# Paired sums in every norm, more down sums by accumulating DMA, and the first x tiles from two queues, in an eight-core streaming encoder step

**Profiler page.** One profiled execution on the slowest core, in us unless ns is written; L12 is line 12 of the kernel. 1 busy time (PEld: TensorE's weight loads), 2 busy tenths in 40 slices (PEclk: granted clock), 3 DMA queues, 4 the chain that ended last, 5 costly groups with the idle time before them and its releaser, 6 DMA issues.

```text
span 3413.2 us, 59445 instructions; the slowest of 8 cores (3400.1 to 3413.2 us)
## 1 busy us (share of the span) xinstructions
PE 3328.2 (98%) x20508; PEld 1866.4 (55%) x20508; DVE 2211.0 (65%) x4003; ACT 1345.9 (39%) x2388; POOL 319.0 (9%) x550
## 2 busy tenths in 40 slices
PE   7999999999999999999999999989999999999998
PEld 3555555555555565555555555544555555555554
DVE  3233665666766652383223998999899998998325
ACT  2111475656775641161112512543426325236113
POOL 0000000000000000000000000001111111111000
PEclk9999999999999999999999999999999999999999
DMA  8333467566445553443343555646675565555644
GB/s 188 58 61 60 85 123 137 102 108 118 81 85 102 97 93 71 75 86 59 64 75 62 100 90 92 119 70 120 117 128 105 89 115 97 102 100 104 120 75 99
DMA packets 96790, 326.88 MB, mean 96 GB/s; under 512 B 13936, under 2 KB 36976, under 8 KB 86256
## 3 DMA queue, kind: packets, MB, share of 16 engines
q0 software_dynamic: 78624, 302.45, 51.0%
q1 hardware_dynamic: 17872, 20.63, 2.0%
HBM read 580.92 MB, written 10.46 MB: 173 GB/s over the span
## 4 chain that ended last, share of the span: by engine, by line
PE 89%; DVE 4%; issue 3%; DMA 2%; ACT 2%; DVEq 0%; ACTq 0%; POOL 0%; SPq 0%; POOLq 0%
PE ps L477 86%; PE ps L700 2%; DMA WS<-win 1%; DMA GU<-wgu 1%; DVE xres L586 1%; DVE xres L584 1%; DVE xbf L605 0%; ACT arena L345 0%; ACT L345 0%; DMA xres<-x 0%; DVE arena L884 0%; PE ps L787 0%; PE ps L754 0%; DVE xres L638 0%; DVE HB L622 0%
## 5 line engine op out<-in xcount | busy, mean ns | idle before, releaser
L477 PE MATMUL ps<-xbf,GU 128*128 128x392 bf16 (+2 forms) x10240 | 1853.2, 340 | 36.0 <-ACT xbf L345 16.3
L477 PEld LDWEIGHTS ps<-xbf,GU 128*128 128x128 bf16 x10240 | 998.6, 98 | 829.8 <-issue 52.5
L477 PE MATMUL ps<-HB,DN 128*128 128x392 bf16 (+2 forms) x5120 | 929.7, 339 | 7.1 <-DVE HB L622 6.7
L345 ACT ACTIVATE SG<-ps 128x448 f32<-128x448 f32 (+2 forms) x640 | 327.9, 516 | 1424.2 <-PE ps L477 1318.3
L622 DVE TENSOR_TENSOR HB<-SG,ps 128x448 bf16<-128x448 f32 (+2 forms) x640 | 373.1, 585 | 641.6 <-PE ps L477 605.2
L477 PEld LDWEIGHTS ps<-HB,DN 128*128 128x128 bf16 x5120 | 497.6, 98 | 403.4 <-issue 14.4
L884 DVE SCALAR_TENSOR_TENSOR arena<-arena,vecs_sb 128x384 f32<-128x384 f32 (+1 forms) x1200 | 700.3, 639 | 7.3 <-DVE arena L884 0.5
L638 DVE SCALAR_TENSOR_TENSOR xres<-ps,xres 128x392 f32<-128x392 f32 (+2 forms) x560 | 329.7, 589 | 304.3 <-PE ps L477 299.5
L477 PE MATMUL ps<-xbf,WS 128*128 128x384 bf16 (+4 forms) x2304 | 370.3, 311 | 10.2 <-DMA WS<-win 4.5
L490 POOL DMA_DIRECT2D GU<-wgu x256 | 137.5, 537 | 2208.9 <-PE ps L477 2045.6
L477 PEld LDWEIGHTS ps<-xbf,WS 128*128 128x128 bf16 x2304 | 189.8, 98 | 160.8 <-issue 17.7
(11 more groups left out here) (98 smaller groups left out, 1496.2 us busy)
## 6 DMA issues: line engine op xcount, KB each, us to landing
GU<-wgu POOLq DMA_DIRECT2D x256, 512.0 KB, 6.5
DN<-wdn POOLq DMA_DIRECT2D x128, 512.0 KB, 9.1
WS<-win POOLq DMA_DIRECT2D x40, 1024.0 KB, 10.0
WS<-wp POOLq DMA_DIRECT2D x30, 1024.0 KB, 9.3
WS<-wout POOLq DMA_DIRECT2D x10, 1024.0 KB, 8.6
xres<-arena POOLq DMA_DIRECT2D x32, 224.0 KB, 3.1
xres<-arena POOLq DMA_DIRECT2D x32, 196.0 KB, 3.0
xres<-x SPq DMA_DIRECT2D x4, 896.0 KB, 20.3
```

What stands on the lines that cost most here:

```text
L345: return lambda e: e.activation(out(), in_(), func, **kw)
L477: ins = e.matmul(out(), l(), r(), start=(first and i == 0), stop=(last and i == npair - 1))
```

**Starting point.**

| what | us |
|---|---|
| median of 3 runs (lowest, highest) | 3417.2 (3415.25, 3921.69) |
| profiled execution, its own time | 3414.75 |
| its span on the slowest core (8 cores 3400.1 to 3413.2) | 3413.2 |
| TensorE busy, share of the span | 3328.2, 98% |
| VectorE busy | 2211.0, 65% |
| ScalarE busy | 1345.9, 39% |
| GpSimd busy | 319.0, 9% |

**Reference program.**

```python
def layer_norm(x, g, b):
    mu = jnp.mean(xf, -1, keepdims=True)
    var = jnp.mean(jnp.square(xf - mu), -1, keepdims=True)
    return ((xf - mu) * lax.rsqrt(var + LN_EPS) * g + b)
def swiglu(x, w_gate, w_up, w_down):
    return (jax.nn.silu(x @ w_gate) * (x @ w_up)) @ w_down
# conv_mixer: u = a * sigmoid(gate); y = silu(layer_norm(depthwise_conv(u) + b)); y @ w_pw2 + b_pw2
for i in range(2):
    x = layer_norm(ALPHA * x + 0.5 * swiglu(x, first ffn of i), ...)
    m = hgrn2_mixer(x) if i == 0 else conv_mixer(x)
    x = layer_norm(ALPHA * x + m, ...)
    x = layer_norm(ALPHA * x + 0.5 * swiglu(x, second ffn of i), ...)
```

**Modification.** The norms add chunk c to chunk c+2 (two chunks in one VectorE instruction of twice the width) where they added c to c+1, and nearly all norms get the modes "p" and "q". In all, the square of two chunks is one ScalarE instruction. The down sums of pass 0,1 of B go through staging for four chunks of eight, those of 1,0 of B and 1,1 of A for all eight (before: four of eight in the last two). The halves of the first two x tiles come from the queues of SyncE and ScalarE, and the load of the second gate-and-up tile no longer waits for x. The pool of hidden tiles shrinks from 9728 to 9408 columns. A path of convolution taps on TensorE that no tile used is taken out. Priorities ("pen") of the scheduler are set anew in many places; lines that change only these are left out below.

```diff
-LNM = {"F1A": "pqxe", "F1B": "p", "HA": "pxe", "F2A": "pqxe", "HB": "pqxe", "F3A": "px", "F2B": "pqxe", "LA": "p", "CA": "pxe", "F3B": "dx", "LB": "e", "CB": "pxe", "F4A": "pqx", "F4B": "pqe"}
-NH = 19
+LNM = {"F1A": "pqxe", "F1B": "px", "HA": "pqxe", "F2A": "pqxe", "HB": "pqxe", "F3A": "pqx", "F2B": "pqx", "LA": "pqx", "CA": "pqxe", "F3B": "pqxe", "LB": "pqe", "CB": "pqxe", "F4A": "pqx", "F4B": "pqe"}
+HCOLS = 9408
 LATE_H = 1
 STAIR = {3: [[(0, 0), (1, 0), (0, 1), (1, 1)], [(2, 0), (2, 1)], [(0, 2), (1, 2), (2, 2)]],
          2: [[(0, 0), (1, 0)], [(0, 1), (1, 1)], [(2, 0), (2, 1)]]}
-VIA = (0, 2, 4, 6)
+V2B, V3B, V4A = (0, 2, 4, 6), (0, 1, 2, 3, 4, 5, 6, 7), (0, 1, 2, 3, 4, 5, 6, 7)
...
-        HB = sb("HB", [128, NH * 512], BF16)
-        SG = sb("SG", [128, 2, 512], F32)
-        ZQ = [sb(f"ZQ{i}", [128, 2, 512], BF16) for i in range(2)]
-        VR = [sb(f"VR{i}", [128, 512], F32) for i in range(1)]
+        HB = sb("HB", [128, HCOLS], BF16)
+        SG = sb("SG", [128, 2, WZ], F32)
+        ZQ = [sb(f"ZQ{i}", [128, 2, WZ], F32) for i in range(2)]
+        VR = [sb(f"VR{i}", [128, WZ], F32) for i in range(1)]
...
-        P_hB = Pool("hb", [HB[:, WB * i:WB * (i + 1)] for i in range(NH * 512 // WB)])
-        P_hA = Pool("ha", [HB[:, WA * i:WA * (i + 1)] for i in range(NH * 512 // WA)])
+        P_hB = Pool("hb", [HB[:, WB * i:WB * (i + 1)] for i in range(HCOLS // WB)])
+        P_hA = Pool("ha", [HB[:, WA * i:WA * (i + 1)] for i in range(HCOLS // WA)])
...
-        def sp_dma(semkey, fn, rd=(), wr=(), byt=0, after=()):
-            rec("sp", 0.2, fn, rd=rd, wr=wr, sem=semkey, byt=byt, after=after)
+        def sp_dma(semkey, fn, rd=(), wr=(), byt=0, after=(), eng="sp"):
+            rec(eng, 0.2 if eng == "sp" else 0.6, fn, rd=rd, wr=wr, sem=semkey, byt=byt, after=after)
 
         RX0 = {0: R("x0"), 1: R("x1")}
 
         def load_x(i, after=()):
             t0, n = FT[i]
             for c0 in (0, 4):
-                sp_dma(f"ix{i}_{c0}", lambda e, c0=c0: e.dma_start(out=xres[:, c0:c0 + 4, t0:t0 + n], in_=xin[i][:, c0:c0 + 4]), wr=xr_r(t0, n, range(c0, c0 + 4)) + ([RX0[i]] if i in RX0 and c0 == 4 else []), byt=2048.0 * n, after=after)
+                sp_dma(f"ix{i}_{c0}", lambda e, c0=c0: e.dma_start(out=xres[:, c0:c0 + 4, t0:t0 + n], in_=xin[i][:, c0:c0 + 4]), wr=xr_r(t0, n, range(c0, c0 + 4)) + ([RX0[i]] if i in RX0 and c0 == 4 else []), byt=2048.0 * n, after=after, eng="act" if i < 2 and c0 else "sp")
...
             nest = Buf(P_nest)
-            lsq = []
-            zf = lambda z: z.v[:].rearrange("p a b -> p (a b)").bitcast(F32)[:, :n]
             b1, b2, va = Buf(P_bg), Buf(P_bg), Buf(P_vr)
             allw = [] if "e" in mode else [r.lw for c0 in range(0, 8, 2) for r in zs(c0)[1] if r.lw is not None]
             allw = allw + list(hold_to)
+            flat = lambda z: z.v[:].rearrange("p a b -> p (a b)")
+            zf = lambda z: flat(z)[:, :2 * n].rearrange("p (a b) -> p a b", b=n)
+            zh = lambda z: flat(z).bitcast(BF16)[:, :2 * n].rearrange("p (a b) -> p a b", b=n)
+            two = lambda c0: zb[:, c0:c0 + 2, t0:t0 + n]
+            row = lambda b, c0, c1: mm(lambda: b.v[:, :n], [(lambda: ones[:], lambda c=c: zb[:, c, t0:t0 + n]) for c in (c0, c0 + 1)], b,
+                                       zb_r(t0, n, range(c0, c0 + 2)) + [Rones, nest], n, first=c1 == 0, last=c1 == 6)
+            prev = sq = None
             for c0 in range(0, 8, 2):
                 zap, zr = zs(c0)
                 zq = Buf(P_zq)
+                half = c0 % 4 == 2
                 if "p" in mode:
-                    V(lambda e, c0=c0, zap=zap: e.tensor_tensor(zb[:, c0, t0:t0 + n], zap()[:, 0, :], zap()[:, 1, :], ALU.add), rd=zr + [nest], wr=zb_r(t0, n, [c0]), n=n, pen=0.200, after=allw)
-                elif "d" in mode:
-                    V(lambda e, c0=c0, zap=zap: e.tensor_copy(zb[:, c0:c0 + 2, t0:t0 + n], zap()), rd=zr + [nest], wr=zb_r(t0, n, range(c0, c0 + 2)), n=2 * n, k=2, pen=0.200, after=allw)
+                    if half:
+                        V(lambda e, c0=c0, a=prev[0], zap=zap: e.tensor_tensor(two(c0 - 2), a(), zap(), ALU.add), rd=prev[1] + zr + [nest], wr=zb_r(t0, n, range(c0 - 2, c0)), n=2 * n, pen=0.200, after=allw)
+                        row(b1, c0 - 2, 0 if c0 == 2 else 6)
                 else:
-                    A(lambda c0=c0: zb[:, c0:c0 + 2, t0:t0 + n], zap, AF.Copy, rd=zr + [nest], wr=zb_r(t0, n, range(c0, c0 + 2)), n=2 * n, pen=0.300, after=allw)
+                    if "d" in mode:
+                        V(lambda e, c0=c0, zap=zap: e.tensor_copy(two(c0), zap()), rd=zr + [nest], wr=zb_r(t0, n, range(c0, c0 + 2)), n=2 * n, k=2, pen=0.000, after=allw)
+                    else:
+                        A(lambda c0=c0: two(c0), zap, AF.Copy, rd=zr + [nest], wr=zb_r(t0, n, range(c0, c0 + 2)), n=2 * n, pen=0.300, after=allw)
+                    row(b1, c0, c0)
                 if "q" in mode:
-                    zq2 = Buf(P_zq)
-                    sq = []
-                    for x, z in ((0, zq), (1, zq2)):
-                        sq.append(A(lambda z=z: zf(z), lambda zap=zap, x=x: zap()[:, x, :], AF.Square, rd=zr + [nest], wr=[z], n=n, pen=0.250, after=allw + lsq))
-                        lsq = sq[-1:]
-                    V(lambda e, c0=c0, zq=zq, zq2=zq2: e.tensor_tensor(zb[:, c0 + 1, t0:t0 + n], zf(zq), zf(zq2), ALU.add), rd=[zq, zq2, nest], wr=zb_r(t0, n, [c0 + 1]), n=n, pen=0.200)
+                    sq = A(lambda zq=zq: zf(zq), lambda zap=zap: zap(), AF.Square, rd=zr + [nest], wr=[zq], n=2 * n, pen=0.300, after=allw + ([] if sq is None else [sq]))
+                    if half:
+                        V(lambda e, c0=c0, zp=prev[2], zq=zq: e.tensor_tensor(two(c0), zf(zp), zf(zq), ALU.add), rd=[prev[2], zq, nest], wr=zb_r(t0, n, range(c0, c0 + 2)), n=2 * n, pen=0.200)
+                        row(b2, c0, 0 if c0 == 2 else 6)
                 else:
-                    A(lambda zq=zq: zq.v[:, :, :n], lambda zap=zap: zap(), AF.Square, rd=zr + [nest], wr=[zq], n=2 * n, pen=0.050, after=allw)
-                cs = (c0,) if "p" in mode else (c0, c0 + 1)
-                mm(lambda: b1.v[:, :n], [(lambda: ones[:], lambda c=c: zb[:, c, t0:t0 + n]) for c in cs], b1,
-                   zb_r(t0, n, cs) + [Rones, nest], n, first=c0 == 0, last=c0 == 6)
-                if "q" in mode:
-                    mm(lambda: b2.v[:, :n], [(lambda: ones[:], lambda c0=c0: zb[:, c0 + 1, t0:t0 + n])], b2,
-                       zb_r(t0, n, [c0 + 1]) + [Rones, nest], n, first=c0 == 0, last=c0 == 6)
-                else:
-                    mm(lambda: b2.v[:, :n], [(lambda: ones[:], lambda c=c, zq=zq: zq.v[:, c, :n]) for c in (0, 1)], b2,
+                    A(lambda zq=zq: zh(zq), lambda zap=zap: zap(), AF.Square, rd=zr + [nest], wr=[zq], n=2 * n, pen=0.300, after=allw)
+                    mm(lambda: b2.v[:, :n], [(lambda: ones[:], lambda c=c, zq=zq: zh(zq)[:, c, :]) for c in (0, 1)], b2,
                        [zq, Rones, nest], n, first=c0 == 0, last=c0 == 6)
+                prev = (zap, zr, zq)
...
-                    gus.append(load(P_gu, w_gu[l, s, j], 1048576, lambda v: v[:].rearrange("p a k c -> p (a k c)"), rd=[RX0[j - 1]] if first and j in (1, 2) else ()))
+                    gus.append(load(P_gu, w_gu[l, s, j], 1048576, lambda v: v[:].rearrange("p a k c -> p (a k c)"), rd=[RX0[0]] if first and j == 2 else ()))
...
         ffn_pass(1, 0, FT_A, GR_A, 3, modes=LNM["F3A"])
-        ffn_pass(0, 1, FT_B, GR_B, 2, modes=LNM["F2B"])
         V(lambda e: e.tensor_scalar(e3[:, 0:8], vecs[:, BGO:BGO + 8], 0.5, None, ALU.mult), [Rvec], [Re3, Rhl], 8)
         V(lambda e: e.memset(fz[:, 0:1], 0.0), [], [Rar], 1)
         V(lambda e: e.memset(halo[:], 0.0), [Rar], RH, 240)
         sp_dma("icc", lambda e: e.dma_start(out=U_s[:, :, :, 0:30], in_=cc_in), rd=[Rar], wr=RUs, byt=245760)
+        ffn_pass(0, 1, FT_B, GR_B, 2, modes=LNM["F2B"], via=V2B)
         K.xp = dict(pen=0.000)["pen"]
-        conv(grp(CT_A), LNM["LA"], LNM["CA"], NPT_T)
+        conv(grp(CT_A), LNM["LA"], LNM["CA"])
         K.xp = 0.0
         sp_dma("oc1", lambda e: e.dma_start(out=cco_s, in_=U_s[:, :, :, 16:46]), rd=RUs, byt=245760)
-        ffn_pass(1, 0, FT_B, GR_B, 3, modes=LNM["F3B"], via=VIA)
+        ffn_pass(1, 0, FT_B, GR_B, 3, modes=LNM["F3B"], via=V3B)
         K.xp = dict(pen=0.100)["pen"]
-        conv(grp(CT_B), LNM["LB"], LNM["CB"], NPT_T)
+        conv(grp(CT_B), LNM["LB"], LNM["CB"])
         K.xp = 0.0
         conv_done = [len(K.ops) - 1]
         sp_dma("oc0", lambda e: e.dma_start(out=cco_p, in_=halo[:]), rd=RH, byt=122880)
-        ffn_pass(1, 1, FT_A, GR_A, 5, True, modes=LNM["F4A"], hold_to=conv_done, via=VIA)
+        ffn_pass(1, 1, FT_A, GR_A, 5, True, modes=LNM["F4A"], hold_to=conv_done, via=V4A)
         ffn_pass(1, 1, FT4_B, GR_B, 5, True, modes=LNM["F4B"])
```

(47 more changed lines are left out.)

21 lines of the change are left out of this document (8 added, 13 removed).

**Effect.** Slower: a run takes 0.58% more time than it did.

The changed kernel took 3440.47 us in the median of 7 runs (3433.59 to 3987.63), beside 3415.25 us for the kernel before. The ratio of the runs compared is 1.0058, interval 1.0046 to 1.007: slower by about 20 us, clear of the noise. (Some runs of either kernel were disturbed by a lower clock on one die, so the comparisons leave those out; the others lie at 3434 to 3440 us here, their median is 3435 us.)

The account below looks back on a forecast made before the run. TensorE was taken as the bound, busy for 3328.2 of 3413.2 us. Terms of 16.5 + 3 + 3 - 2 = 20.5 us gave 3396.7 us, range 3382 to 3413 us.

Parts of the forecast that it names:

- The matmul term: On TensorE, in the norms: 100 matmuls against ones go through the new modes, saving 16.5 us.
- five products: Savings of the removed norm matmuls by column width: 7.8 + 2.1 + 1.9 + 4.1 + 0.6 = 16.5 us.
- the charge for the sums' new owner: VectorE, 2100 to 2700 us: 91 to 96% busy, but TensorE waits little, largest 5.8 of 6.4 us; no charge.
- The staged sums: Down sums: accumulating DMAs move 112 more sums from VectorE to ScalarE and GpSimd, gaining 3 us.
- fresh waits: TensorE's new waits on staging of the down sums, allowed for as a loss of 2 us.
- The rival that the prediction called strongest: Down sums: staging slots stall TensorE 0.3 us at each of 160 sums, 48 us, giving 3445 us; no separate chance.
- The x loads: At the start: two queues and an earlier second weight tile reorder bytes rather than add rate, gaining 3 us.

**Why the prediction was wrong.**

**The main cause.** The change takes 100 matmuls off TensorE, which was busy for 98% of the span, but it makes TensorE wait longer than it works less. On two of the eight cores of either trace some matmul records are missing; in the median of the six with complete records TensorE worked 8.5 us less and stood idle 28.2 us more. Its waits for VectorE grew by 26.1 us (30.1 to 56.2 us), those for ScalarE by 1.5 us and those for DMA by 0.1 us. VectorE did not have more to do in all: its busy time fell from 2211.0 to 2191.5 us. What changed is how late its results come in the order that was laid out in advance. The largest share, 17.3 us, lies between 1800 and 3050 us, where VectorE also does the convolution's taps (idle there 20.6 us before, 37.9 us after).

Of the parts, the new norms cost most on the kernel before, and the other parts pay back only some of it. The loop is the way in which chunks are paired (c with c+2, two chunks at once), with the buffers it needs; the modes say which norms get pair sums and on which engine their last step runs. These are medians of the runs compared:

| norms | staged sums and x loads | priorities | us |
|---|---|---|---|
| before | before | before | 3415 |
| new loop, modes before | before | before | 3423 |
| new modes, loop before | before | before | 3497 |
| new | before | before | 3469 |
| new | new | before | 3455 |
| new | new | new | 3435 |
| before | before | new | 3468 |
| new loop, modes before | new | new | 3454 |
| new modes, loop before | new | new | 3455 |
| new | sums before, x loads new | new | 3479 |

Step by step from the first row: both parts of the norms +54 us (3469), the staged sums and x loads -14 us (3455), the priorities -20 us (3435), which leaves 20 us. Another way through the same table: the priorities alone +53 us (3468), the new loop, the staged sums and the x loads -14 us (3454), the modes -19 us (3435). So which part is to blame depends on what it is added to, and no single one carries the 20 us.

**The matmul term was too large.** The prediction counted 100 matmuls against ones that go and priced them at 16.5 us. The count was right, 20408 weight loads for 20508. (Two of its five products, 1.9 and 4.1 us, come out at 1.8 and 4.0 us from the same rows.) TensorE's busy time fell by 8.5 us. With only the modes of the norms put back in the changed kernel it rose by 13.1 us, so the matmuls themselves are worth about that. The rest probably went back through the clock, which falls after idle time: the mean granted clock of the median core was 0.995 before and 0.990 after.

**The step that failed is the charge for the sums' new owner.** The prediction wrote that VectorE is 91 to 96% busy from 2100 to 2700 us "but TensorE waits little for it", and put the cost of giving VectorE the new pair sums at nothing. The 6.4 us that it read are the waits for one line, the affine step of the norms. All waits for VectorE in those 600 us are 13.7 us, of 16.6 us that TensorE stood idle there, and over the whole span 30.9 us. And VectorE counts not by its load alone: TensorE takes its instructions in the order laid out in advance, so when one result comes late, everything queued behind it waits too. The norms alone, loop and modes, on the kernel before took TensorE's waits for VectorE from 30.1 to 74.8 us, those for ScalarE from 24.4 to 42.0 us, and the time to 3469 us.

In the changed kernel the waits from 1800 to 3050 us grew for the affine step of the norms and the product of gate and up that VectorE forms (HB), and for ScalarE's activation (SG). Those for the pair sums did not: 3.7 us before for both kinds, 3.0 us after. First the slowest core of the kernel before, then core 6 of the changed one, both with complete records:

```profile
PE ps L477 <- DVE xbf L605: 6.4, 2, 5.8
PE ps L477 <- DVE HB L622: 5.4, 4, 2.3
```

```profile
PE ps L473 <- DVE xbf L603: 13.2, 2, 8.1
PE ps L473 <- DVE HB L620: 9.8, 6, 2.4
PE ps L473 <- ACT SG L344: 4.6, 1, 4.6
```

The longest wait for a pair sum stands in the recurrence, at 964 us, and it shows what an order does:

```profile
958.62 2.35 DVE L584 TENSOR_TENSOR xres<-xres,VR 128x1024 f32<-128x1024 f32 x2
...
960.89 1.45 DVE L603 TENSOR_SCALAR xbf<-xres,vecs_sb 128x512 bf16<-128x512 f32 x3
...
963.40 2.08 DVE L558 TENSOR_TENSOR xbf<-xres 128x896 bf16<-128x896 f32 x2
...
964.62 0.90 PE L473 MATMUL ps<-xbf,ones 128*128 128x448 bf16 x2 [9.42 <-DVE xbf L558]
```

From 955 to 963 us VectorE works mostly through the norm of a 512-column tile (L584, L603). The pair sum of the next norm (L558) starts only at 963.40 us, and TensorE, whose next instruction is the matmul on that sum, stands for 9.42 us. That norm (first feed-forward of part B) had pair sums of the means before the change too. The wait of 9.4 us needs the new norms and the new priorities together: with the new norms but the old priorities the longest wait for such a sum there is 1.4 us, and with the old modes 1.2 us.

**The staged sums were taken for a small gain of 3 us less 2 us of fresh waits, and they gain more.** The rival that the prediction called strongest, staging slots that stall TensorE for 48 us, did not come about: TensorE's waits for ScalarE and for DMA together grew by 1.6 us. That its 3445 us lie near the 3440 us measured is luck. With all down sums back as they were, the kernel with the new norms and priorities took 3479 us instead of 3435, so moving 112 sums off VectorE is worth 44 us there. Under the old priorities the same step, with the x loads, took 3469 to 3455 us, so only 14 us. They were priced by waits of the kernel before, in which VectorE did not yet have the new sums. A small cost is in the trace: VectorE itself waits 11.2 us for accumulating DMAs before its pair sums. Staging alone on the kernel before was not run.

**A term was missing altogether: the order.** The 20 scheduler priorities were left out of the sum as if they were neutral. Alone on the kernel before they cost about 50 us (3468 us, ratio 1.0137), most of it in the recurrence, and the new order also makes ScalarE load its function tables 207 times instead of 165, at 1.28 us each. How much of the 50 us is the table loads was not separated. In the changed kernel the same priorities are a gain: with the old ones put back it takes 3455 us, 20 us more. From 850 to 1250 us the idle time is 11.3 us with old modes and old priorities, 38.8 us with old modes and new priorities, 27.4 us with the new norms and old priorities, and 13.8 us with both new (core 6). The priorities fit the norms that they come with and hurt others.

**The x loads were taken for 3 us.** On the slowest core the idle time of the first 85 us went from 24.6 to 23.4 us, but in the median of the cores with complete records from 23.1 to 24.6 us; with the x loads put back it was 23.5 us and the kernel took 3432.7 us in the one run that can be compared, so no gain can be measured. The first lines of the changed trace, x halves and first matmul:

```profile
13.40 0.58 DVE L506 CAST xbf<-xres 128x800 bf16<-128x800 f32 x1 [7.06 <-DMA xres<-x]
...
17.45 0.58 DVE L506 CAST xbf<-xres 128x800 bf16<-128x800 f32 x1 [3.46 <-DMA xres<-x]
...
18.45 7.52 PE L473 MATMUL ps<-xbf,GU 128*128 128x400 bf16 x32 [18.45 <-ACT e L344]
```

The first half of x was cast at 13.40 us and the second at 17.45 us, where the kernel before had them at 7.95 and 14.48 us; the first matmul starts 3 us later and finds its second weight tile there, which saves the 4.6 us that the kernel before waited for that tile. The DMA engines are 92% busy in the first 40 us before and 94% after, so the bytes only changed places. The Trainium skill says the same in "Trainium Kernel Development and Optimization", Key Constraints: transfers issued by different engines share the same 16 DMA engines and interleave, and only issue time is saved; the trace agrees.

**Gaps cost twice.** After its long gaps TensorE ran at its lower clock for a few microseconds. Rows of the changed trace, granted clock in the column behind GpSimd's busy time:

```profile
2268.10 2.88 PE L473 MATMUL ps<-xbf,GU 128*128 128x448 bf16 x8 [5.11 <-DVE xbf L603]
...
2272.05 1.68 PE L473 MATMUL ps<-xbf,GU 128*128 128x448 bf16 x8
```

```profile
964.60:967.00 2.40, 2.38 (x7) 1.01 (x8) 2.29 (x3) 1.48 (x3) 0.00 (x0) 0.50 0.00 0
2268.00:2271.00 3.00, 2.90 (x9) 1.29 (x10) 3.00 (x4) 2.41 (x4) 0.00 (x0) 0.57 0.00 0
2272.00:2274.00 2.00, 2.00 (x13) 1.03 (x11) 1.04 (x2) 1.69 (x3) 0.00 (x0) 1.00 0.01 4
```

After the gap of 9.42 us the granted clock was 0.50, that is 1.2 GHz where 2.4 GHz is the full one. After a gap of 5.11 us eight matmuls of 448 columns took 2.88 us at a granted clock of 0.57, so mostly 1.2 GHz, and 4 us later eight of the same took 1.68 us at the full clock. Two kernels with the same 20408 matmuls show what it sums to, in the median of the cores with complete records: busy 3315.5 us with 109.0 us of idle time (the changed kernel), 3320.8 us with 148.3 us of it (the same with the down sums put back). The Trainium skill, "TensorE: Matmul & The Clock Gate", Part 1: The HAM clock gate, names these two levels and says that idleness brings the lower one; the rows agree. The prediction priced all matmuls at one pace.

**What stays open.** The parts do not add: modes alone +80 us, priorities alone +50 us, all together +20 us. No part taken out of the changed kernel makes it faster by an amount that can be measured, so the loss can't be put to one line of it; that the norms' modes cost so much is shown only under the order of the kernel before. Every edit also lays the order anew, and how much of the modes' 80 us is VectorE's added work (pair sums and 12 affine steps taken from ScalarE) and how much a worse order was not separated. With the modes put back in the changed kernel the idle time from 1800 to 3050 us fell only to 28.4 us, so 8 us of the growth there have another source. One norm that no longer starts before all its chunks are written is a candidate for a part of the rest; it was not tried.

**What to carry to other kernels.**

When TensorE is the bound and its queue is laid out in advance, work taken off it is won only if the results that it needs next still come in time. The total load of the engine that hands them over does not say so: here it fell by 20 us while TensorE waited 26 us longer for it. Before calling waits for an engine small, add up all its lines in the stretch where the new work lands. Compare cores of the same rank with complete records: the slowest core before and the fastest after would have shown 13.5 us of work saved where like cores show 8.5 us. Treat a reordering as a change of its own: here 20 priorities moved the time by 50 us up on one version and 20 us down on another, and changed how often ScalarE loads its tables, so a part tested alone under the priorities of another version says little about the whole.

**What the runs showed of the hardware that was not expected.**

The prediction had no term for the clock. After a gap of 5 us the granted clock was 0.57 for about 3 us, and 39 us more idle time went with 5 us more busy time for the same matmuls. Accumulating DMAs proved cheap beside most weight loads: with 192 of them instead of 80, a staged sum of 224 KB landed after 3.5 us instead of 3.1 us, and weight tiles for gate and up after 6.3 us instead of 6.5 us. The weights of the mixers, 1 MB each, landed later: 11.0, 10.1 and 9.9 us instead of 10.0, 9.3 and 8.6 us.
